# In three experts, GpSimd makes the last 256 columns of each weight chunk's low part

**Profile.** The page is one execution under the profiler, slowest core; times in us unless marked ns, Lnnn a source line. Parts: engine busy times, 40 slices in busy tenths (PEclk is TensorE's granted clock), DMA queues, the critical chain, the costliest instruction groups (busy, mean ns, idle before and its releaser), DMA issues.

```text
span 2016.2 us, 26061 instructions
## 1 busy us (share of the span) xinstructions
PE 1964.3 (97%) x9454; PEld 1631.0 (81%) x9454; DVE 1505.1 (75%) x1572; ACT 1242.6 (62%) x1329; POOL 77.5 (4%) x96
## 2 busy tenths in 40 slices
PE   7999999999999999999999999999899999999998
PEld 6978887888888887788777887778688889788886
DVE  6685546677989999998999899999865556655554
ACT  5555444565777777777777777777644455545443
POOL 0002000001000000000000000010000012000000
PEclk9999999999999999999999999999999999999999
DMA  8348553446999999999999999999655545344550
GB/s 333 119 148 299 209 200 134 163 151 242 365 383 379 365 387 391 406 383 378 392 400 396 370 387 395 397 405 395 248 209 187 188 157 185 131 155 179 187 189 29
DMA packets 79662, 555.13 MB, mean 275 GB/s; under 512 B 8976, under 2 KB 9104, under 8 KB 17632
## 3 DMA queue, kind: packets, MB, share of 16 engines
q1 hardware_dynamic: 73728, 523.01, 67.6%
q0 software_dynamic: 5840, 30.85, 4.1%
HBM read 544.91 MB, written 12.58 MB: 277 GB/s over the span
## 4 chain that ended last, share of the span: by engine, by line
PE 80%; DVE 9%; ACT 5%; issue 4%; DMA 1%; POOL 0%; DVEq 0%; SPq 0%; ACTq 0%
PE ps L604 24%; PE ps L606 24%; PE ps L605 24%; DVE wlo L2096 5%; ACT whi L1579 4%; PE ps L939 1%; DVE probt L2388 1%; PE ps L815 1%; PE ps L1275 0%; PE ps L1251 0%; PE ps L1282 0%; DMA h<-in_route 0%; PE ps L1151 0%; PE ps L1131 0%; DVE resid L2146 0%
## 5 line engine op out<-in xcount | busy, mean ns | idle before, releaser
L2096 DVE TENSOR_TENSOR wlo<-raw,whi 128x2048 fp32r<-128x2048 f32 (+4 forms) x504 | 1137.0, 2260 | 280.2 <-ACT whi L1579 273.8
L1579 ACT ACTIVATE whi<-raw 128x2048 fp32r<-128x2048 f32 (+4 forms) x505 | 949.7, 1883 | 185.2 <-PE ps L606 174.0
L604 PE MATMUL ps<-whi,xth 128*128 128x512 f32 (+3 forms) x1840 | 734.4, 399 | 9.8 <-DVE wlo L2096 5.5
L606 PE MATMUL ps<-whi,xtl 128*128 128x512 f32 (+3 forms) x1840 | 712.2, 387 | 0.0
L605 PE MATMUL ps<-wlo,xth 128*128 128x512 f32 (+3 forms) x1840 | 710.8, 386 | 0.0
L604 PEld LDWEIGHTS ps<-whi,xth 128*128 128x128 f32 x1840 | 347.7, 189 | 82.1 <-DVE wlo L2096 12.8
L606 PEld LDWEIGHTS ps<-whi,xtl 128*128 128x128 f32 x1840 | 347.2, 189 | 68.9
L605 PEld LDWEIGHTS ps<-wlo,xth 128*128 128x128 f32 x1840 | 348.4, 189 | 61.3
L606 PE MATMUL ps<-whi,htl 128*128 128x512 f32 (+2 forms) x580 | 224.5, 387 | 0.0
L604 PE MATMUL ps<-whi,hth 128*128 128x512 f32 (+2 forms) x568 | 221.2, 389 | 1.9 <-DVE wlo L2096 1.8
L605 PE MATMUL ps<-wlo,hth 128*128 128x512 f32 (+2 forms) x568 | 219.1, 386 | 0.0
(11 more groups left out here) (426 smaller groups left out, 1432.6 us busy)
## 6 DMA issues: line engine op xcount, KB each, us to landing
raw<-in_stream SPq DMA_DIRECT2D x475, 1024.0 KB, 6.9
raw<-in_stream SPq DMA_DIRECT2D x16, 768.0 KB, 4.6
bc<-in_rows POOLq DMA_DIRECT2D x4, 1024.0 KB, 6.7
slot_rows<-in_blank POOLq DMA_DIRECT2D x7, 512.0 KB, 10.2
kc<-slot_rows POOLq DMA_DIRECT2D x7, 512.0 KB, 8.4
sum_rows<-r POOLq DMA_DIRECT2D x7, 512.0 KB, 8.4
raw<-in_stream SPq DMA_DIRECT2D x4, 832.0 KB, 6.2
raw<-in_stream SPq DMA_DIRECT2D x4, 640.0 KB, 3.8
```

Of the source, the lines that this page charges most:

```text
L604: pe.matmul(o, ah, bh, start=start, stop=False, skip_group_check=True)
L606: return pe.matmul(o, al, bh, start=False, stop=stop, skip_group_check=True)
L1579: act.activation(whi[:, c.split, 0:c.width], raw[:, c.raw, 0:c.width], ACT.Copy).then_inc(hi_done, 1)
L2096: dve.tensor_tensor(wlo[:, c.split, 0:c.width], raw[:, c.raw, 0:c.width], f32(whi[:, c.split, 0:c.width]), ALU.subtract).then_inc(lo_done, 1)
```

**Starting point.**

- median of three runs: 2018.95 us
- the profiled execution, its own time: 2018.12 us
- its span, first to last instruction: 2016.2 us
- PE busy: 1964.3 us, 97%
- DVE busy: 1505.1 us, 75%
- ACT busy: 1242.6 us, 62%
- POOL busy: 77.5 us, 4%
- granted TensorE clock: 0.996

**Computes.**

```python
top_v, top_i = lax.top_k(logits, TOP_K)          # TOP_K = 2 of N_EXPERTS = 8
top_w = jax.nn.softmax(top_v, axis=-1)
gates = jnp.sum(jax.nn.one_hot(top_i, N_EXPERTS, dtype=jnp.float32) * top_w[..., None], axis=1)
for e in range(N_EXPERTS):                       # D_FF_EXPERT = 3584
    y = y + gates[:, e:e + 1] * swiglu(xt, w_gate[e], w_up[e], w_down[e])
```

**Change tried.** In the three experts in `FEW`, DVE subtracts only the first 1792 columns of a chunk (`lo` with `few`), and GpSimd subtracts the last 256 into a tile of its own, `lo_end` (three buffers, in place of tiles that are idle here), counted by `ends_done`. PE waits for both counts ahead of each such chunk, and the matmul that used these columns (the last `k` block of a gate chunk, the last quarter of a down chunk) becomes two matmuls of 256 columns, one on `wlo` and one on `lo_end` (`end_apart`). SP waits for `ends_done` too before it loads over a `raw` buffer, and its 36 loads of such an expert after the first six are written out and no longer a loop. GpSimd's stores no longer wait for their landing; ACT and DVE wait for the landing of the store two experts back itself, and `y_kept` goes.

```diff
@@ SP
-            def load(c, row=None):
+            def load(c, row=None, ends=None):
                 if not (isinstance(c.n, int) and c.n < RAW):
                     sp.wait_ge(lo_done, c.n - RAW + 1)
+                if ends is not None:
+                    sp.wait_ge(ends_done, ends)
...
+                    if e in FEW:
+                        for j in range(LB, 3 * U_E):
+                            load(Chunk(base + j), mine + j, ends_before(e) + j - LB - 1)
+                    else:
+                        with sp.Fori(0, ROUNDS_E - 1) as it:
...
@@ GpSimd
                     pool.dma_start(sum_rows[e * P:(e + 1) * P, :], r[:, e % 2, :]).then_inc(sem("y_out"), 16)
-                    pool.wait_ge(sem("y_out"), 16 * (e + 1))
-                    pool.sem_inc(sem("y_kept"), 1)
...
+                def ends(e, a, b):
+
+                    with pool.Fori(0, b - a) as it:
+                        for j in range(LB):
+                            c = Chunk(AT["f1"] + 3 * U_E * e + 1 + LB * a + j, it)
+                            pool.wait_ge(hi_done, c.n + 1)
+                            pool.tensor_tensor(lo_end[:, c.split, :], raw[:, c.raw, CW - FU:CW], f32(whi[:, c.split, CW - FU:CW]),
+                                               ALU.subtract).then_inc(ends_done, 1)
+
+                pool.sem_inc(ends_done, 2)
                 load(1)
-                for e in range(NE - 2):
-                    load(e + 2)
+                for e in range(NE - 1):
+                    if e < NE - 2:
+                        load(e + 2)
+                    if e + 1 in FEW:
+                        ends(e + 1, 0, 1)
                     store(e)
-                store(NE - 2)
+                    if e + 1 in FEW:
+                        ends(e + 1, 1, ROUNDS_E)
@@ PE
+                def end_apart(o, ah, al, bh, bl, c, start, stop):
+                    pe.matmul(o, ah, bh, start=start, stop=False, skip_group_check=True)
+                    pe.matmul(o[:, 0:512 - FU], ah, bl[:, 0:512 - FU], start=False, stop=False, skip_group_check=True)
+                    m = pe.matmul(o[:, 512 - FU:512], ah, lo_end[:, c.split, :], start=False, stop=stop and al is None,
+                                  skip_group_check=True)
+                    if al is not None:
+                        m = pe.matmul(o, al, bh, start=False, stop=stop, skip_group_check=True)
+                    return m
...
                         chunk(c)
+                        if ends is not None:
+                            pe.wait_ge(ends_done, ends + j)
...
                             kk = 4 * j + k
+                            if k == 3 and ends is not None:
+                                m = end_apart(ps[0][:, :], xth[:, kk, q * P:(q + 1) * P], xtl[:, kk, q * P:(q + 1) * P],
+                                              wh[:, k, :], wl[:, k, :], c, start=False, stop=(kk == 7))
+                                continue
...
@@ ACT and DVE, outputs
-                    act.wait_ge(sem("y_kept"), e + 1)
+                    if e > 1:
+                        act.wait_ge(sem("y_out"), 16 * (e - 1))
...
@@ DVE
-            def lo(c):
+            def lo(c, few=False):
                 dve.wait_ge(hi_done, c.n + 1)
+                if few:
+                    dve.tensor_tensor(wlo[:, c.split, 0:CW - FU], raw[:, c.raw, 0:CW - FU], f32(whi[:, c.split, 0:CW - FU]),
+                                      ALU.subtract).then_inc(lo_done, 1)
+                    return
```

More of the change, by code:

```diff
@@ L308, in program @@
             pass
+        with nc.sbuf_tensor("lo_end", [P, SPLIT, FU], F32R) as lo_end:
+            pass
         vc = sb("vc", [P, T, MLA_H, NOPE])
@@ L428, in load_experts @@
                     for j in range(LB):
[L429 to L432, removed]
+                        load(Chunk(base + j), last + 2 if j == 2 else mine + j,
+                             ends_before(e - 1) + 3 * U_E - RAW - 1 + j if e - 1 in FEW else None)
+                    if e - 1 in FEW:
+                        sp.wait_ge(ends_done, ends_before(e - 1) + 3 * U_E)
+                    if e in FEW:
[4 more added lines that the diff above has]
+                            for j in range(LB):
+                                load(Chunk(base + LB + j, it), mine + it * LB + LB + j)
                     last = mine
@@ L545, in exchange_rows @@
                 pool.wait_ge(sem("xg_in"), 16 * 2 * T)
-                load(1)
-                for e in range(NE - 2):
-                    load(e + 2)
+                def ends(e, a, b):
+                    with pool.Fori(0, b - a) as it:
+                        for j in range(LB):
+                            c = Chunk(AT["f1"] + 3 * U_E * e + 1 + LB * a + j, it)
[3 more added lines that the diff above has]
+                pool.sem_inc(ends_done, 2)
+                load(1)
+                for e in range(NE - 1):
[3 more added lines that the diff above has]
+                        ends(e + 1, 0, 1)
                     store(e)
-                store(NE - 2)
+                    if e + 1 in FEW:
+                        ends(e + 1, 1, ROUNDS_E)
+                pool.wait_ge(sem("y_out"), 16 * (NE - 1))
                 pool.wait_ge(sem("rt_back"), 1)
@@ L904, in gate_up, with down_few @@
                         m.then_inc(used, 1)
-                def down_few(c, u, q, first, last):
+                def down_few(c, u, q, first, last, ends=None):
                     chunk(c)
+                    if ends is not None:
+                        pe.wait_ge(ends_done, ends)
                     pe.wait_ge(sem("e_ht"), u + 1)
@@ L913, in down_few @@
                             cut = slice(n * 512, (n + 1) * 512)
+                            if n == 1 and k == 1 and ends is not None:
+                                m = end_apart(ps[2 + 4 * q + n][:, :], hth[:, k, 0:P], None, wh[:, k, cut], wl[:, k, cut], c,
+                                              start=False, stop=last)
+                                continue
                             pe.matmul(ps[2 + 4 * q + n][:, :], hth[:, k, 0:P], wh[:, k, cut], start=first and k == 0, stop=False,
@@ L918, in down_few, with down @@
                     m.then_inc(used, 1)
-                def down(c, u, q, first, last, final=False, halves=range(2)):
+                def down(c, u, q, first, last, final=False, halves=range(2), ends=None):
                     if 0 in halves:
                         chunk(c)
+                        if ends is not None:
+                            pe.wait_ge(ends_done, ends)
                         pe.wait_ge(sem("e_ht"), u + 1)
@@ L928, in down @@
                         for k in range(2):
+                            if n == 1 and k == 1 and ends is not None:
+                                m = end_apart(ps[2 + 4 * q + n][:, :], hth[:, k, cut], htl[:, k, cut], wh[:, k, 512:1024],
+                                              wl[:, k, 512:1024], c, start=False, stop=last)
+                                continue
                             m = mm3(ps[2 + 4 * q + n][:, :], hth[:, k, cut], htl[:, k, cut], wh[:, k, n * 512:(n + 1) * 512],
@@ L953, in scatter_last, with unit @@
                                   start=True, stop=True).then_inc(sem("e_sc"), 1)
-                def unit(e, q, j, base, rounds, u, few_now=False, few_before=False):
+                def unit(e, q, j, base, rounds, u, few_now=False, few_before=False, ends=None):
                     if j == 0 and not (isinstance(u, int) and u == 0):
@@ L960, in unit @@
                         turn_gates()
-                    gate_up(q, Chunk(base, rounds), Chunk(base + 1, rounds))
+                    gate_up(q, Chunk(base, rounds), Chunk(base + 1, rounds), ends=None if j == 0 and few_now else ends)
                     if j in GATHER_AT and e is not None:
@@ L986, in expert @@
                     few = e in FEW
+                    done = ends_before(e) + 1 - 2 if few else None
                     if isinstance(e, int) and e == 0:
@@ L990, in expert @@
                     else:
-                        unit(e, q, 0, base, rounds, U_E * e, few, e - 1 in FEW)
-                    unit(e, q, 1, base + 3, rounds, U_E * e + 1, few)
+                        unit(e, q, 0, base, rounds, U_E * e, few, e - 1 in FEW,
+                             done if few else ends_before(e - 1) + 3 * U_E - 1 if e - 1 in FEW else None)
+                    unit(e, q, 1, base + 3, rounds, U_E * e + 1, few, ends=done and done + 3)
                     for lo_u, hi_u in ((2, 6), (6, 10), (10, U_E)):
@@ L995, in expert @@
                             for j in range(lo_u, hi_u):
-                                unit(ahead, q, j, base + 3 * j, rounds, U_E * e + j, few)
+                                unit(ahead, q, j, base + 3 * j, rounds, U_E * e + j, few, ends=done and done + 3 * j)
                             continue
@@ L1004, in expert @@
                             for j in range(lo_u, lo_u + 2):
```

(11 more changed lines are left out.)

9 lines of the change are left out of this document (6 added, 3 removed).

**Forecast.** The prediction took a 7.92 us loop through gate a, including DVE's subtraction, to set small experts' units. 33 x 0.0 + 6 x 0.30 = +1.8 us on the profiled 2018.1 gave 2019.9, said as 2020, range 2008 to 2032.

**Effect.** New time over old: 1.0025, so close to no change.

The changed kernel takes 2023.76 us (median of 11 runs, 2022.14 to 2024.78), the kernel before, on the same chip, 2018.47 (11 runs, 2016.15 to 2021.48). The ratio is 1.0025, 95% interval 1.0015 to 1.0034: slower by 5 us. The prediction took 0.2% (4.0 us) for the least that can be told from no change; that lies inside the interval. It said 2020 us in a range of 2008 to 2032. The profiled execution of after has a span of 2020.3 us, 4.1 more than before's 2016.2.

A forecast was written before the change was run, and what follows sets the result against it.

The forecast's parts named there:

- its own case: The forecast itself, GpSimd's piece ending 0.44 to 0.63 us after DVE's part: 2015 to 2022 us, chance 0.46.
- a piece dearer than a quarter: Rival: part of the 2.26 us of a 1024-column GpSimd operation is fixed; +10.4 us at 0.3 fixed, chance 0.32.
- The piece waits for DVE's part: GpSimd's piece and DVE's subtraction of the same chunk lock each other out, so the piece starts when DVE's part ends.
- p = 0.57: Time from the end of DVE's part to the end of GpSimd's piece: 0.57 us, a quarter of 2.26.
- 33 ordinary units at 0.0: Small experts' units, leaving out first units and the six behind gathering units: no change in time, 0.0 us each.
- B: Loop through gate b (PE, ACT's rounding, DVE's low part): 7.61 us, 0.31 to spare; 7.92 after the change.
- Six units behind at +0.30: Units behind the small experts' gathering units, where PE already waits at gate b: +0.30 us each, +1.8 in all.
- What A gains (0.27), B takes: Ordinary units: the gate a loop shortens by 0.27 us, but the gate b loop lengthens to 7.92, so nothing changes.
- A: Loop from gate a to the next unit's gate a, through DVE's subtraction and multiplication: 7.92 us, becoming 7.65.
- a common queue: DVE's three low parts and GpSimd's three pieces per unit, serialized by the lock: 7.35 us a round, under 7.92.
- Split, GpSimd's DMAs, written-out loads at nothing: Split matmuls (+0.013 us each, one in the gate b loop), GpSimd's moved DMAs and SP's written-out loads: no visible cost.
- What would show it: Expected signs: DVE parts 2.02 us, PE waiting at gate b, small experts about 113; against: DVE parts past 2.3.

The follow-up runs named there:

- the zeros: The changed kernel, but GpSimd fills its pieces with zeros instead of subtracting, in a written-out loop; 2010.95 us, ratio 0.9959 to the kernel before.
- the late wait: The changed kernel, but PE waits for GpSimd's piece only right before the matmul that reads it; 2016.26 us, ratio 0.9984 to the kernel before.

**Why the prediction was right, and where it was off.**

The mechanism is as forecast, the time is 3.8 us off. It lies in the stated range, but above the 2015 to 2022 that the prediction gave its own case. "Slower" had a chance of 0.38, most of it (0.32) for a piece dearer than a quarter; at p = 0.60 the piece stayed under the 0.63 that it named for this, and the rest of the few us came by terms that the sum had wrong. Step by step:

- *The piece waits for DVE's part.* Right, in all 126; and DVE's part takes 2.36 us behind a held piece and 2.03 free. The rule of the Trainium skill (page "SBUF — State Buffer", section "Who interferes with whom") agrees with this. The section also says that a GpSimd instruction which only writes SBUF does not contend with such a DVE instruction, and that too the runs show: beside the zeros DVE's part takes 2.02 us every time.
- *p = 0.57.* Measured 0.60. By the prediction's own 39 x 0.03 this is +1.2 us (contained in the terms below), and its bound for "slower" was p = 0.63. The scaling was right: 0.32 at 128 columns, 0.60 at 256, 2.26 at 1024, close to 0.04 + 2.19 ns a column. The 115 ns of the same page of the Trainium skill (section "A bandwidth-pool intuition that's wrong (but worth ruling out)"), which it gives for a DMA issued by GpSimd, would have made an estimated p of 0.72 on top of a quarter of the free duration; here the piece ends sooner.
- *33 ordinary units at 0.0.* This is the step that failed. For 27 of them it held on average: +0.02 each, 0.4 us in all. The other six are the gathering units themselves, which the prediction counted as ordinary because it looked for the cost behind them; the 0.31 us that B has to spare was read in unit 5. Their PE queue has no slack: before, nothing waits between the first matmul of unit 6 and the next unit, and four transposes of rows (785.39) stand in it. So the 0.30 us at gate b (782.50) is added whole: +0.28 and +0.34, 1.9 us in six units. The late wait takes it away (8.05, 8.04), which shows the cause.
- *Six units behind at +0.30.* +0.26 and +0.16; 1.3 us where 1.8 was said. With the late wait +0.10 of each stays, so not all of it is the piece at gate b: DVE's part for the next gate a is held there to 2.55 us, with the late wait too.
- *The expert behind.* Not in the sum: +0.28 in its unit 1 three times, 0.8 us. The last piece ends at 847.79 and PE's gate b of unit 0 starts behind it, at 847.93; ACT's next gate b rounding and DVE's part follow 0.3 us later in the unit than before, and in unit 1 PE waits for the down chunk's low part 0.88 us where it waited 0.59. The late wait takes all but 0.04 of the 0.28 away. Before, and then after:

```profile
859.63 0.47 PE L604 MATMUL ps<-whi,hth 128*128 128x512 f32 x1 [0.59 <-DVE wlo L2096]
```

```profile
845.21 2.58 POOL L566 TENSOR_TENSOR lo_end<-raw,whi 128x256 fp32r<-128x256 f32 x1 [0.43 <-ACT whi L1639]
...
859.46 0.47 PE L633 MATMUL ps<-whi,hth 128*128 128x512 f32 x1 [0.88 <-DVE wlo L2161]
```

- *What A gains (0.27), B takes.* The sum of zero held, the path to it only in part. The ordinary units are 7.7 us (units 2, 4 and 12) or 8.0 to 8.3. Where the gate a part runs free, A is about as short as said, and the unit gains 0.16 to 0.18. Where the piece ahead holds it (2.30 us), A has gained nothing, and these units lose 0.03 to 0.17. That the two cancel to +0.02 is luck as much as forecast. The prediction let the lock set an order and the rate of a common queue (7.35 us a round, under the loop), but not hold single parts of loop A. The late wait shows the size: with B relieved 2.1 us came (3 x 0.71), where the zeros, without the lock, gave 8.4 (3 x 2.80) in the same units. By the sums of the table, PE's early wait costs 1.9 us an expert (113.68 to 111.78), and what is left when no PE wait names the piece 2.1 (to 109.69).
- *Split, GpSimd's DMAs, written-out loads at nothing.* Right: 1.0002 [0.9992, 1.0011] without the pieces. SP's waits, and the pieces ahead of GpSimd's load, are not in that run; the kernel with zeros has both and is the fastest of all.
- *What would show it.* Parts of 2.03 us, pieces ending 0.5 to 0.6 us behind them, PE's wait moved from the transposes to gate b at 0.3 us a unit, and small experts of about 113 us all came (113.7). But so did, in part, a sign of being wrong: DVE's parts past 2.3 us, 44 of 126. What the prediction tied to it, that the queue of DVE and POOL decides, did not follow: the late wait leaves that queue as it is and takes 7.5 us off.

The terms that were missed or mis-sized, 1.9 + 0.8 + 0.4 - 0.5, are 2.6 us, and with the forecast's 1.8 make the 4.4 of the trace. The medians differ by 5.3, which the interval (3.0 to 6.9 us) does not tell from 4.4. The two spans are no better a measure than the medians, because single executions differ by some us outside the experts: unit 1 of the first expert starts at 501.46 us in the profile before, at 499.57 after, and anywhere from 499.10 to 502.81 in the eight profiles of this case, in no order of the changes.

**What to carry to other kernels.**

A second engine that shuts out the first takes less off a path than the work it does: here GpSimd's share of a subtraction cost DVE and PE more than it saved, though DVE had 10% less to do. When such a piece is kept, put its wait at the one instruction that reads it, and use it only where holding the next instruction of the other engine costs nothing, as for gate a here. And when a wait of a few tenths of a us is added to every round of a loop, look for the rounds whose queue is already full, and for the first round after the loop: they pay it whole.

**What the hardware showed that was not expected.**

- GpSimd's recorded 2.53 us for a piece is mostly its wait for DVE: the same operation took 0.81 to 0.91 us where it came first, and a held one ends 0.60 after DVE's part, sooner than 0.81, so it seems that some of its start lies under the wait.
- A matmul of 128 columns between wider ones saves no time in proportion: from the first start to the last, 512, 384, 128, 512 and the next take 0.74 us where 512, 256, 256, 512 and the next take 0.70.
